# First norm by tile, and the first input projection's weights in two transfers

**Trace summary.** The page is one execution under the profiler, slowest core; times in us unless marked ns, Lnnn a source line. Parts: engine busy times, 40 slices in busy tenths (PEclk is TensorE's granted clock), DMA queues, the critical chain, the costliest instruction groups (busy, mean ns, idle before and its releaser), DMA issues. The chain is left out here.

```text
span 1712.3 us, 20946 instructions
## 1 busy us (share of the span) xinstructions
PE 1372.7 (80%) x7966; PEld 755.2 (44%) x7966; DVE 458.3 (27%) x994; ACT 343.0 (20%) x732; POOL 305.2 (18%) x403
## 2 busy tenths in 40 slices
PE   5999989939977777777739998686799877777771
PEld 3544555625544444444424444453455444444440
DVE  1066444241100100100034987224111000100004
ACT  3144323121100000000022544442111000000002
POOL 1110010111211111111106757000121111111110
PEclk9999868869999999999969999788899999999996
DMA  7810110489999999999983005003999999999994
GB/s 206 259 51 1 19 31 13 53 342 418 419 420 420 420 421 420 420 421 420 403 303 141 0 0 203 15 13 156 379 419 419 421 421 421 419 420 419 421 409 187
DMA packets 99154, 477.80 MB, mean 279 GB/s; under 512 B 25586, under 2 KB 28690, under 8 KB 49912
## 3 DMA queue, kind: packets, MB, share of 16 engines
q1 hardware_dynamic: 86040, 452.41, 65.5%
q0 software_dynamic: 13056, 24.62, 5.3%
HBM read 467.24 MB, written 28.27 MB: 289 GB/s over the span
## 5 line engine op out<-in xcount | busy, mean ns | idle before, releaser
L1618 PE MATMUL psum<-ring,arena 128*64 128x256 f32 x4096 | 472.0, 385 | 94.2 <-DMA ring<-in_w_expert_up 56.2
L1618 PEld LDWEIGHTS psum<-ring,arena 128*64 128x64 f32 x4096 | 293.9, 138 | 254.7 <-DMA ring<-in_w_expert_up 78.0
L1639 PE MATMUL psum<-ring,arena 128*64 128x512 f32 x1024 | 242.3, 615 | 77.4 <-issue 75.7
L1742 POOL COPY arena<-arena 128x1 int32 (+1 forms) x122 | 23.2, 190 | 841.3 <-DVE arena L1720 645.5
L1639 PEld LDWEIGHTS psum<-ring,arena 128*64 128x64 f32 x1024 | 80.5, 140 | 194.6 <-issue 190.9
L1720 DVE COPY arena<-psum 128x512 f32<-128x512 f32 x64 | 44.3, 691 | 329.7 <-PE psum L1639 329.7
L2183 PE MATMUL psum<-arena,ring 128*128 128x512 f32 x256 | 113.2, 601 | 1.5 <-PEq L121 1.5
L1711 DVE TENSOR_TENSOR arena<-psum,arena 128x256 f32<-128x256 f32 x64 | 27.2, 424 | 304.3 <-ACT arena L1683 304.3
L2426 DVE SCALAR_TENSOR_TENSOR psum<-arena,psum 128x512 f32<-128x512 f32 x136 | 102.8, 756 | 14.4 <-PE psum L2197 9.8
L1677 ACT ACTIVATE arena<-psum 128x512 f32<-128x512 f32 x64 | 38.2, 597 | 322.1 <-PE psum L1605 322.1
L2144 POOL TENSOR_TENSOR ring<-ring 128x512 f32<-128x512 f32 x72 | 91.6, 1273 | 37.9 <-ACT ring L2324 24.3
(11 more groups left out here) (408 smaller groups left out, 1242.9 us busy)
## 6 DMA issues: line engine op xcount, KB each, us to landing
ring<-in_w_expert_gate SPq DMA_DIRECT2D x64, 2048.0 KB, 34.3
ring<-in_w_expert_up SPq DMA_DIRECT2D x64, 2048.0 KB, 34.5
ring<-in_w_expert_down SPq DMA_DIRECT2D x64, 2048.0 KB, 34.5
ring<-in_w_pw SPq DMA_DIRECT2D x4, 2048.0 KB, 25.1
ring<-y_rows SPq DMA_DIRECT2D x16, 512.0 KB, 6.9
ring<-in_w_in_mix SPq DMA_DIRECT2D x3, 2048.0 KB, 42.3
ring<-in_w_out_mix SPq DMA_DIRECT2D x1, 4096.0 KB, 18.7
ring<-in_w_pw SPq DMA_DIRECT2D x1, 4096.0 KB, 12.8
```

Of the source, the lines that this page charges most:

```text
L1618: last = nc.tensor.matmul(P[q * CAP:(q + 1) * CAP, bank, 0:HF], Q["xt"][:, c, h, :], w[:, h, c, q * HF:(q + 1) * HF], start=(h == 0 and c ...
L1639: last = nc.tensor.matmul(P[q * CAP:(q + 1) * CAP, 4, :], Q["hidt"][:, c, h, :], ring(u)[2][:, h, c, q * HB:(q + 1) * HB], start=(h == 0 a ...
```

**Timings so far.**

- median of three runs: 1719.28 us (1716.49 to 1721.05)
- span of the profiled execution: 1712.3 us
- mean granted TensorE clock in it: 0.928
- TensorE matmul busy: 1372.7 us (80%)
- VectorE, ScalarE, GpSimd busy: 458.3, 343.0, 305.2 us
- share of the chain that ended last: SyncE's issue queue, TensorE, DMA: 18%, 17%, 5%

**Computes.**

```python
def rmsnorm(x, g):
    xf = x.astype(jnp.float32)
    y = xf * lax.rsqrt(jnp.mean(xf * xf, axis=-1, keepdims=True) + EPS)
    return (y * g.astype(jnp.float32)).astype(x.dtype)

def ab_mixer(h, state, w_in, ...):        # h = rmsnorm(x, norm_mix[0])
    z = h @ w_in
    qa, ka, va, qk_pre, v_pre, gates, og = jnp.split(z, SPLITS, axis=-1)
    # (A) window attention on qa, ka, va with a relative bias; (B) mLSTM on qk_pre, v_pre, gates, og
    return jnp.concatenate([att, out_b], axis=-1) @ w_out, ...
...
x = x + y                                 # then RMSNorm and a mixture of 32 experts, then layer 1
```

**Modification.** Each tile of the first norm goes its own way. ScalarE squares a tile, takes its root with the mean's factor and EPS as scale and bias of the same instruction, and copies the tile that was turned two steps earlier. VectorE takes the reciprocal and scales that tile. The table of the root is asked for ahead of the first tile. The gain of the norm and the constants are loaded after the first tile of x instead of after and before all of them. The 128 key columns of WQA are loaded ahead of the mask constants, the other 512 after them, each with a semaphore of its own. TensorE turns the four prompt tiles first, then makes the bias line, starts the first group of products when the four prompt tiles are copied, and turns the sample tile behind that group. VectorE copies the bias line after the norm. The scratch tile of the squares and the PSUM bank of the sample tile are others.

```diff
--- before.py
+++ after.py
@@ -180,8 +180,8 @@
 
 
 
-        n_gain_in, n_squares, n_means, n_roots, n_h_ready, n_turned, n_copied = (
-            sem(f"norm_{x}") for x in "gain_in squares means roots h_ready turned copied".split())
+        n_gain_in, n_squares, n_roots, n_h_ready, n_turned, n_copied = (
+            sem(f"norm_{x}") for x in "gain_in squares roots h_ready turned copied".split())
         HALVES = 2 * TT + 1
         w1a_in, w1b_in, vec_in, st_in, samples_in = (sem(f"ahead_{x}") for x in "w1a w1b vec st samples".split())
 
@@ -199,14 +199,18 @@
                 sp.dma_start(self.G, self.gain.rearrange("(a d) -> a d", a=1).to_broadcast((128, D))).then_inc(n_gain_in, 16)
 
             def act(self, act, link):
-                ss, ms = SM[:, 0:NT], SM[:, 8:8 + NT]
+                nc.scalar.activation(SM[:, 17:18], SM[:, 18:19], ACT.Sqrt)
                 for t in range(NT):
                     self.wait_x(act, t)
                     r = rows(t)
-                    link(nc.scalar.activation(self.JUNK[0:r, :], X[0:r, t, :], ACT.Square, accum_out=ss[0:r, t:t + 1]))
-                nc.scalar.activation(SM[:, 16:17], part[:, 0:1], ACT.Square).then_inc(n_squares, 1)
-                act.wait_ge(n_means, self.at(1, 1))
-                nc.scalar.activation(SM[:, 24:24 + NT], ms, ACT.Sqrt).then_inc(n_roots, 1)
+                    nc.scalar.activation(self.JUNK[0:r, :], X[0:r, t, :], ACT.Square, accum_out=SM[0:r, t:t + 1])
+                    nc.scalar.activation(SM[:, 16:17], SM[:, 18:19], ACT.Square).then_inc(n_squares, 1)
+                    act.wait_ge(n_squares, t + 1)
+                    nc.scalar.activation(SM[0:r, 24 + t:25 + t], SM[0:r, t:t + 1], ACT.Sqrt, scale=1.0 / D, bias=SM[0:r, 200:201]).then_inc(n_roots, 1)
+                    if t >= 2:
+                        self.copies(act, t - 2)
+                self.copies(act, NT - 2)
+                self.copies(act, NT - 1)
 
             def copies(self, act, t):
                 if t == TT:
@@ -243,17 +247,11 @@
                     last.then_inc(n_turned, 1)
 
             def dve(self, dve, link):
-                ss, ms, rt, rr = SM[:, 0:NT], SM[:, 8:8 + NT], SM[:, 24:24 + NT], SM[:, 32:32 + NT]
-                dve.wait_ge(n_squares, self.at(1, 1))
-                nc.vector.tensor_scalar(ms, ss, 1.0 / D, EPS, ALU.mult, ALU.add).then_inc(n_means, 1)
-                dve.wait_ge(n_roots, self.at(1, 1))
-                link(nc.vector.reciprocal(rr, rt))
                 for t in range(NT):
+                    r = rows(t)
+                    dve.wait_ge(n_roots, t + 1)
+                    link(nc.vector.reciprocal(SM[0:r, 32 + t:33 + t], SM[0:r, 24 + t:25 + t]))
                     self.scale(dve, t)
-
-            def pe(self, pe):
-                for t in range(NT):
-                    self.turn(pe, t)
 
 
 
@@ -412,7 +410,7 @@
         carve(AR, KT * TOK + NT * 512, kt=(TT, BH, 64), squares=(BH, 128))
         M["spw"] = M["kt"].rearrange("p t h d -> p (t h d)")
 
-        names = """wqa_in wqk_in wva_in wg_in wv_in wog_in wo_in mc_in sink_in wc_in rel_in gmr_in cbuf_in rel_set line_made
+        names = """wqa_in wqb_in wqk_in wva_in wg_in wv_in wog_in wo_in mc_in sink_in wc_in rel_in gmr_in cbuf_in rel_set line_made
                    line_out m_row line_stored bias_in cbuf_turned cbuf_copied pads_set ones_set dense dense_copied
                    projs srow_set srow_made srow_turned projs_copied kcache_in vcache_in scored shifted exped probs pt_turned pt_copied att
                    att_copied conv_in conv_q qb_made sk_turned sk_copied s_scored s_logits s_exp s_probs s_pturned
@@ -432,13 +430,15 @@
         wi = A["w_in_mix"][0].rearrange("(k p) n -> p k n", p=128)
 
         def mixer_sp(sp):
-            sp.dma_start(KC[:, :], A["keep"]).then_inc(keep_in, 16)
             for t in range(TT):
                 sp.dma_start(X[:, t, :], A["x_prompt"][0, t * 128:(t + 1) * 128, :]).then_inc(x_in[t], 16)
+                if t == 0:
+                    norm0.sp(sp)
+                    sp.dma_start(KC[:, :], A["keep"]).then_inc(keep_in, 16)
             sp.dma_start(X[0:NS_, TT, :], A["x_sample"][:, 0, :]).then_inc(x_in[TT], 16)
-            norm0.sp(sp)
+            sp.dma_start(WQA[:, :, 512:640], wi[:, :, 512:640]).then_inc(E["wqa_in"], 16)
             sp.dma_start(M["mc"], A["mixc"]).then_inc(E["mc_in"], 16)
-            sp.dma_start(WQA, wi[:, :, 0:640]).then_inc(E["wqa_in"], 16)
+            sp.dma_start(WQA[:, :, 0:512], wi[:, :, 0:512]).then_inc(E["wqb_in"], 16)
             sp.dma_start(WN[:, :, 0:128], wi[:, :, C_VA:C_QK]).then_inc(E["wva_in"], 16)
             sp.dma_start(WN[:, :, 128:136], wi[:, :, C_G:C_OG]).then_inc(E["wg_in"], 16)
             sp.dma_start(WQK, wi[:, :, C_QK:C_V]).then_inc(E["wqk_in"], 16)
@@ -554,18 +554,18 @@
         def mixer_pe(pe):
 
             cat = lambda n: M["mc"][:, mlay[n][0]:mlay[n][0] + mlay[n][1]]
+            pe.wait_ge(keep_in, 16)
+            for t in range(TT):
+                norm0.turn(pe, t)
             pe.wait_ge(E["mc_in"], 16)
             pe.wait_ge(E["rel_in"], 16)
             pe.wait_ge(E["rel_set"], 1)
             nc.tensor.matmul(P[0:AH, 7, 0:384], M["rel"][0:33, :], cat("bucket")[0:33, :], start=True, stop=True).then_inc(E["line_made"], 1)
-            pe.wait_ge(keep_in, 16)
             pe.wait_ge(E["cbuf_in"], 16)
             for c in range(4):
                 last = nc.tensor.transpose(P[:, 6, 128 + c * 24:152 + c * 24], M["cbuf"][0:24, c * 128:(c + 1) * 128], ident[0:24, 0:24])
             last.then_inc(E["cbuf_turned"], 1)
-            norm0.pe(pe)
-            pe.wait_ge(n_copied, HALVES)
-            pe.wait_ge(E["cbuf_copied"], 1)
+            pe.wait_ge(n_copied, 2 * TT)
             HT = M["ht"]
 
             def product(g, k):
@@ -598,6 +598,11 @@
             for g in range(len(HEADS_IN)):
                 for k in range(KT):
                     product(g, k)
+                if g == 0:
+                    norm0.turn(pe, TT)
+                    pe.wait_ge(E["wqb_in"], 16)
+            pe.wait_ge(n_copied, HALVES)
+            pe.wait_ge(E["cbuf_copied"], 1)
             pe.wait_ge(E["wva_in"], 16)
             pe.wait_ge(E["wg_in"], 16)
             for g in range(len(HEADS_IN), VA_END):
@@ -881,11 +886,8 @@
 
         def mixer_act(act):
             link = Chain(act, act_seq)
-            act.wait_ge(keep_in, 16)
             act.wait_ge(small_set, 1)
             norm0.act(act, link)
-            for t in range(NT):
-                norm0.copies(act, t)
             cp = lambda o, i: nc.scalar.activation(o, i, ACT.Copy)
             qa, kd = M["qa"], M["kdup"]
 
@@ -1071,12 +1073,14 @@
         def mixer_dve(dve):
             link = Chain(dve, dve_seq)
             V = nc.vector
-            V.memset(SM[:, :], 0.0).then_inc(small_set, 1)
+            V.memset(SM[:, 0:200], 0.0)
+            V.memset(SM[:, 201:256], 0.0)
+            V.memset(SM[:, 200:201], EPS).then_inc(small_set, 1)
             V.memset(M["rel"][32:33, :], -BIG).then_inc(E["rel_set"], 1)
+            norm0.dve(dve, link)
             dve.wait_ge(E["line_made"], 1)
             link(V.tensor_copy(M["line"][0:AH, :], P[0:AH, 7, 0:384]))
             V.tensor_copy(M["sbias"][0:AH, :], M["line"][0:AH, 127:256]).then_inc(E["line_out"], 1)
-            norm0.dve(dve, link)
             dve.wait_ge(E["cbuf_turned"], 1)
             for c in range(4):
                 last = V.tensor_copy(M["qks"][:, c, :, 0:3], P[:, 6, 128 + c * 24:152 + c * 24].rearrange("p (b j) -> p b j", j=3))
@@ -1436,7 +1440,7 @@
             ffn0.scale(dve, link, 4)
             return link.n
 
-        norm0 = Norm(0, A["norm_mix"][0], M["ht"], M["hn"], M["gain"], 0, AR[:, 0:D], lambda e, t: e.wait_ge(x_in[t], 16))
+        norm0 = Norm(0, A["norm_mix"][0], M["ht"], M["hn"], M["gain"], 5, M["qa"].rearrange("p a b -> p (a b)")[:, 0:D], lambda e, t: e.wait_ge(x_in[t], 16))
 
 
 
@@ -1952,7 +1956,6 @@
                 bc = lambda v, n: v.unsqueeze(2).to_broadcast((128, NT, n))
                 ge = m5[:, 0:4, :].rearrange("p a t -> p (a t)").rearrange("p (t g) -> p t g", g=NG)
                 V.memset(lg, 0.0)
-                V.memset(SM[:, 200:201], EPS)
                 V.tensor_scalar(m5[:, 11, :], count_row[:, 0:NT], 256.0, -SKIP, ALU.mult, ALU.add)
                 V.tensor_scalar(m5[:, 10, 0:1], part[:, 0:1], 2.0, None, ALU.mult)
                 ffn.wait_stored(dve, range(TT))
```

**Estimate beforehand.** The prediction took the serial first norm to hold back TensorE, busy afterwards; 6.2 us gained less about 0.7 for the sample's turn left some 5.5 off, with an average 0.5 stall risk, forecasting 1714.0 us, range 1709 to 1720.

**Effect.** New time over old: 0.9973, so close to no change.

| | before | after |
|---|---|---|
| median of 20 runs | 1718.91 us (1711.57 to 1721.41) | 1713.71 us (1706.97 to 1717.04) |
| ratio | | 0.9973, 95% interval 0.9961 to 0.9984 |
| span of the traced execution | 1712.3 us | 1714.8 us |

The ratio is worth 4.6 us of 1718.9. The two traced executions stand the other way round. Single executions scatter by some 10 us, so the traces are used here to see where time goes, not for the verdict.

The account below looks back on a forecast made before the run.

Parts of the forecast that it names:

- The sum: First norm, from last prompt tile's landing: 14.3 us with the gain load, ScalarE's work to 21.4, first product about 21.8.
- its last wait: End of the first norm: ScalarE's last copies end at 21.4 us and the first product follows at about 21.8.
- The gain at the first product: TensorE's first product, at 27.98 us before, was to start at about 21.8, a gain of 6.2 us.
- The sample tile's turn among the products: Sample tile's turn, now standing among TensorE's first products, was to give back about 0.7 us.
- The weights' margin: Gate columns landing at 55.0 us, needed at about 57: possible stall of 0 to 2 us, on average 0.5.
- The other side: ScalarE's norm: some nine table loads of 1.28 us add about 11 us, kernel about 1724; slower overall had chance 0.09.
- the head's gain is carried: TensorE from first product on: whatever that product gains reaches the expert layers, as long as weights arrive in time.
- The outcome that the prediction held likeliest: Whole kernel: faster by over 0.3%, chance 0.52, against 0.39 for within 0.3% and 0.09 for slower.

**Why the time fell by less than the products gained, and which steps of the prediction failed.**

**Main cause.** The kernel became 4.6 us faster (ratio 0.9973) because TensorE's first product starts at 21.04 us instead of 27.98 in the traced executions, and TensorE is busy almost without a gap from there to about 200 us (some 3 us of gaps, before and after). It starts early because each tile is squared, rooted, scaled, turned and copied on its own while the next one lands. With the norm taken all at once again, and all else left changed, the first product went to 25.62 us, and the kernel took 0.9992 of the time before (0.9976 to 1.0007, which still overlaps the changed kernel's 0.9961 to 0.9984). By the traces the two changes of the loads count as well. With the gain loaded behind the tiles again, its landing held the first scaling from 6.8 to 14.0 us and the first product came at 23.82; with the 640 weight columns in one transfer, TensorE waited 2.7 us for them and started at 22.04. The times of these two kernels (0.9989 and 0.9984) cannot be told from the changed kernel's. The three losses (4.6, 2.8 and 1.0 us at the first product) overlap and do not add up to 6.9. That the bias line now stands behind the turns was not taken back by itself. It probably counts too: the mask constants that the line needs landed at about 16.2 us in the changed kernel, and the first turn, which would stand behind it, started at 7.72.

**The sum: near in size, its last wait right in one execution and wrong in another.** The prediction let ScalarE's copies end the norm at 21.4 us and the first product follow at 21.8. The copies ended at 19.96: from the square of the last prompt tile at 14.07 ScalarE needed 5.9 us, where the sum had 7.1 from 14.3. In the traced execution the product then still waited for TensorE's own products of the bias line and its turns of the conv buffer, 19.11 to 21.1 us, which now stand between the turns and the first product. They ran at half speed there. With the first group of products computed twice, the same program up to there ran them at full speed, and the first product started at 20.08, right behind the last copy at 20.02, which is the wait that the prediction named. The gain at the first product was 6.9 us, or 7.9 in that other execution, where 6.2 was forecast. The sample tile's turn among the products cost about 0.6, as forecast (0.7).

**A term was left out: the first group of products at half speed.** The sum took the first group, the 128 key columns, to last as long as later groups, 6.9 us. In the traced execution of the changed kernel it took 8.63, since records followed every 0.86 us up to 24.3 us and every 0.43 from there. Of the 6.9 us at the first product this took 1.7 and the sample tile's turn 0.6, so 4.65 were left at the first attention scores. With the 640 columns in one transfer, and with dummy work on TensorE, the granted clock in that stretch is on record as 0.50 (1.2 of 2.4 GHz), and it rises to 1.00 in the middle of the group; for the changed kernel itself the half speed is read from the spacing of the records. The Trainium skill, "TensorE: Matmul & The Clock Gate", section "Part 1: The HAM clock gate", says that the lower level is the default and that activity of the engine lifts it; the traces agree, with 0.50 granted after a wait of 2.7 us without a product. Dummy products and turns in the gaps of the norm did not mend it: the group still took 8.83 us. The loss does not come in every execution: with the first group computed twice, both passes ran at full speed, 14.0 us together. By that trace the scores of the changed kernel would come at about 69.8 us (an estimate: that kernel's 76.78 less 6.96 for the second pass), a gain of 7.2 instead of 4.65. That the measured 4.6 us is so near the 4.65 of one trace is therefore partly chance.

**The weights' margin: wrong.** The prediction set 0.5 us aside for the projection's gate columns, which would land at about 55 us, just when they are needed: it took their 43.5 us from issue to landing over unchanged. They landed at 24.0 us, needed at 57.8, and no product waited for them. Before, GpSimd's store of the bias line was issued at 18.76 us, while these columns were under way, and took 36.1 us; after, the bias line is made behind the norm, its store was issued at 21.80 and took 36.6, and the columns were nearly in by then. In all six traced kernels that make the line behind the norm the columns took 10.3 to 13.4 us. That the store held them back is read from the traces and was not tried. The Trainium skill, "DMA: Bandwidth & Descriptors", section "Issuing engines are not separate DMA queues", says that transfers started by ScalarE, SyncE or GpSimd run on the same 16 DMA engines and interleave; 43.5 against 10.6 us for the same 32 KB fits that.

**The other side did not come.** The prediction's strongest way to a slower kernel was that ScalarE reloads its table at each change between square and root, nine loads or about 11 us. The trace has one load, at 0.75 us, and squares, roots and copies alternate behind it without another. The Trainium skill, "ScalarE: Activation LUTs", section "Table sets: the hidden batching unit", says that cheap functions, the copy among them, stand in every set beside one costly function, such as the root; the trace agrees for the copy, and the square asked for no load of its own either.

**That the head's gain is carried: right, with scatter.** In the seven traced kernels the work from the first scores to the router's weights takes 129.0 to 129.6 us, wherever it starts. With the first group computed twice the kernel took 1.0023 of the time before (1.0007 to 1.0039), where the changed kernel took 0.9973. Behind 202 us the same work takes 65.7 to 66.1 or about 68.8 us, and then 77.85 or 79.37. In the traced executions of before and after, the longer one had the clock granted in full later (0.50 against 0.58, then 0.88 against 0.94). In that pair this hid all of 4.3 us; over 20 runs of each kernel it did not. What picks the shorter or the longer kind stays open. So does the kernel with dummy work at 0.9945 (4 runs): its scores came only 0.8 us earlier than those of the changed kernel, and that does not pay for 4.8 us.

The predicted 1714.0 us lies 0.3 from the measured median of 1713.71, but partly by luck. The prediction's own terms, 6.2 less 0.7 and 0.5 off 1719.28, give 1714.3. Of them the gain at the first product was set 0.7 too low and the 0.5 for the weights did not come, while the 1.7 of the clock was missing; these go against each other. The outcome that the prediction held likeliest, faster by over 0.3% (0.52), did not come: the gain is 0.27%, though its interval of 0.16 to 0.39% reaches over that line.

**What to carry to other kernels.**

Where a stage begins with a reduction over tiles that land one after the other, run the whole chain by tile and load what the first tile needs beside it; an operand that lands last (here the gain, which the first scaling awaited for 7.2 us) holds up the whole chain. Price the first products behind a phase of short bursts as a range, from rows at both clock levels and not from the steady part alone: the same group took 8.6 us in one execution and 7.0 in another. Where executions scatter by more than the gain, compare marks along the traces and leave the verdict to the ratio over many runs.

**What the runs showed of the hardware.**

- After 2.7 us without a product (640 columns in one transfer) TensorE's granted clock was 0.50 and stayed there for some 4 us of products. A wait of 0.62 us ahead of the first product was followed by products at 0.50 in the kernel with dummy work, and a wait of 0.61 us at the same place by products at full speed in the kernel with the loads in the old order. So the length of the last wait alone does not tell the level.
- The same program up to its first group of products ran that group in 8.6 us in one execution and at 7.0 us per pass in another, and started it at 21.04 and 20.08 us.
- The granted clock of the changed kernel is recorded as 1.00 from the start, while its products ran at half speed until 24.3 us. The spacing of the records (0.86 against 0.43 us) tells it; the clock's row does not.
- With the same instructions, one stretch of the program took 65.7 to 66.1 or about 68.8 us and the next 77.85 or 79.37, and nothing between, over seven traced executions.
